# Moving the slots of the low weights by 128 bytes in a split-precision network kernel

## The chip, the cores and the metric

One core of a Trainium2 chip runs the whole program. The metric is the device time of one execution in microseconds (us). A core has TensorE (PE in the rows, its weight loads PEld), VectorE (DVE), ScalarE (ACT), GpSimd (POOL) and SyncE (SP), and an on-chip memory of 128 partitions (SBUF) that all of them read.

## What is computed

The reference is a network of two parts on 256 positions of 1024 features. The first part has two layers that mix three kinds of attention. The second has four layers, each of two feed-forward blocks with a mixer between them (a gated recurrence, an mLSTM or a windowed attention) and a gated addition behind. Nearly all of the arithmetic is in the products with weights; the feed-forward block, which occurs eight times, is the largest (D is 1024, D_FF is 2816):

```
h = x + 0.5 * swiglu(rmsnorm(x, g), w_gate_up, w_down)     # twice per layer, four layers
swiglu(x, gu, down) = (silu(x @ gate) * (x @ up)) @ down
```

All inputs are float32, and the products have to come near float32 precision.

## The kernel before

**Split precision.** Each float32 operand is written as a sum of a high part, rounded to the format in which TensorE multiplies at full rate (F32R), and a low part, the remainder. A product of weights and x is then three: high weights with high x (line 140), low weights with high x (line 141), high weights with low x (line 146). The weights are what TensorE holds (128x128), x is what it streams (256 columns).

```
140  pe.matmul(out, self.w_hi[:, s, j0:j0 + width], rhs_hi, start=start, ...)
141  pe.matmul(out, self.w_lo[:, s, j0:j0 + width], rhs_hi, start=False, ...)
146  pe.matmul(out, self.w_hi[:, s, j0:j0 + width], rhs_lo, start=False, stop=last, ...)
```

Lines 155, 156 and 160 are the same three with the roles exchanged: x is held, the weights are streamed.

**Chunks.** All weights are laid out as 781 chunks of 128x1024 float32, 4096 bytes per partition. SyncE loads a chunk into one of four slots of `w_raw` (line 80), ScalarE rounds it into one of six slots of `w_hi` (line 92), VectorE subtracts and writes the remainder into one of six slots of `w_lo` (line 100), TensorE uses it for eight (or more) tiles of 128 columns, that is 512 bytes per partition each. Semaphores order the four steps; the work of each engine is written out by hand, five chunks ahead of TensorE (AHEAD = NS - 1).

**Order of the products.** In a feed-forward block (`ffn`) the first tile takes line 140 and line 141 in turn for two chunks, then line 146 alone for a dozen products or more; `sum_squares` (line 370, four products of one column) stands between. All other tiles go 140, 141, 146 for each of the eight 128-column tiles. In the second tile two transposes (`rstd_rows`, line 410) come in between. TensorE loads the weights of a product while the product ahead of it is still streaming x.

**Where the operands lie.** The tensors lie one behind the other in the order of their allocation in `setup`, each of the large ones a multiple of 512 bytes long per partition; two tensors that nothing reads or writes stand between as pads:

```
757  k.w_hi = k.sb("w_hi", [P, NS, CH], F32R)
758  k.sb("low_apart", [P, LOW_APART])
759  k.w_lo = k.sb("w_lo", [P, NS, CH], F32R)
760  k.sb("x_apart", [P, X_APART])
761  k.xh = [k.sb(f"xn_hi{b}", [P, KD, S], F32R) for b in range(2)]
762  k.xl = [k.sb(f"xn_lo{b}", [P, KD, S], F32R) for b in range(2)]
```

The pads are 96 and 48 floats, 384 and 192 bytes. `xh`, `xl` and the split intermediate results `h_hi` and `h_lo` follow each other, so all that TensorE streams in lines 140, 141 and 146 has one phase modulo 512 bytes, and each slot and each 128-column tile of the weights has the phase of its tensor.

Of the kernel before, what the change touches and what calls it, by code (L numbers as in the profile page):

```python
# [18 lines left out]
FT = FF // P  # L19
CH = 1024  # L20
NS = 6
LOW_APART, X_APART = 96, 48
NR = 4
TURN = 12
WARM = 26
# [4109 lines left out]
```

## Time and profile before

| | us |
|---|---|
| median of 3 runs | 2413.33 |
| lowest and highest | 2412.53, 2420.59 |
| the profiled execution, its own time | 2411.01 |
| its span, first to last instruction | 2408.8 |

The busy share of TensorE is 100% of the span, of its weight loads 98%, of VectorE 72%, of ScalarE 55%, of GpSimd 4%; the DMA queue that loads the weights fills 52.3% of the DMA engines' time. The granted clock of TensorE is 1.00 of 2.4 GHz in the mean.

How to read it: a product's busy time reaches from its start to a modelled end, and the next one starts before that end, so busy time says little about the rate. The rate is the distance from one start to the next, which the timeline gives in steps of 0.01 us; over a run of products it can be told to a fraction of a nanosecond. A timeline row merges equal instructions that follow each other: its start is that of the first, its length runs to the end of the last, and xN is how many.

### The profile page before, as it was taken

The page shows a single profiled execution, that of the slowest core. Times are in us where ns is not written, and L with a number is a line of the kernel's source. Part 1 is how long each engine was busy: PE and PEld are TensorE (multiplying, and loading weights), DVE is VectorE, ACT ScalarE, POOL GpSimd, SP SyncE. Part 2 cuts the span into 40 slices and gives each one's busy share as a digit, 9 for nine tenths or more (in the row PEclk, how much of TensorE's full clock was granted, in tenths as well). Part 3 has the DMA queues.
Part 4 walks back from the last instruction along what each step waited for, and adds up shares of the span by engine and source line. Part 5 has one row for each costly group of instructions (what it writes and reads, how often), then busy time and mean ns, then how long its engine had stood idle before and what let it go on. Part 6 is the DMA issues. An engine that isn't in the chain of part 4 may idle for free.

```text
span 2408.8 us, 51817 instructions
## 1 busy us (share of the span) xinstructions
PE 2396.9 (100%) x20462; PEld 2367.8 (98%) x20462; DVE 1725.2 (72%) x2425; ACT 1317.2 (55%) x2019; POOL 90.1 (4%) x91
## 2 busy tenths in 40 slices
PE   9999999999999999999999999999999999999999
PEld 9999999999999999999999999999999999999999
DVE  8878867668776686667766776688667766877666
ACT  5756655447654464454644554466445544765444
POOL 1000000001100000000000000000000000220000
PEclk9999999999999999999999999999999999999999
DMA  7315327565365546545465566644665655535663
GB/s 270 116 63 173 123 79 227 190 195 164 120 196 194 190 158 221 194 164 194 146 204 191 178 199 195 196 133 136 198 195 180 201 192 192 164 126 185 197 195 124
DMA packets 115378, 418.86 MB, mean 174 GB/s; under 512 B 12832, under 2 KB 14112, under 8 KB 114976
## 3 DMA queue, kind: packets, MB, share of 16 engines
q1 hardware_dynamic: 114096, 412.40, 52.3%
q8 instruction: 109, 1.79, 0.3%
q0 software_dynamic: 560, 2.10, 0.3%
q10 hardware_dynamic: 576, 2.27, 0.3%
q14 instruction: 37, 0.30, 0.0%
HBM read 414.62 MB, written 2.10 MB: 173 GB/s over the span
## 4 chain that ended last, share of the span: by engine, by line
PE 94%; DVE 3%; ACT 2%; DMA 1%; issue 0%; ACTq 0%; SPq 0%; DVEq 0%
PE ps_gu L140 17%; PE ps_gu L146 17%; PE ps_gu L141 17%; PE ps_acc L140 8%; PE ps_acc L146 8%; PE ps_acc L141 8%; PE ps_acc L2740 1%; PE ps_acc L2298 1%; DVE w_lo L100 1%; PE ps_misc L140 1%; PE ps_gu L2334 1%; PE ps_misc L146 1%; PE ps_misc L141 1%; PE ps_sum L140 1%; PE ps_sum L146 1%; PE ps_sum L141 1%
## 5 line engine op out<-in xcount | busy, mean ns | idle before, releaser
L100 DVE TENSOR_TENSOR w_lo<-w_raw,w_hi 128x1024 fp32r<-128x1024 f32 x781 | 953.0, 1228 | 373.8 <-ACT w_hi L92 366.3
L140 PE MATMUL ps_gu<-xn_hi,w_hi 128*128 128x256 f32 x3832 | 1053.3, 279 | 1.7 <-DVE w_lo L100 0.8
L141 PE MATMUL ps_gu<-xn_hi,w_lo 128*128 128x256 f32 x3832 | 1044.9, 276 | 0.0
L92 ACT ACTIVATE w_hi<-w_raw 128x1024 fp32r<-128x1024 f32 x781 | 819.3, 1056 | 355.0 <-PE ps_gu L146 260.4
L146 PE MATMUL ps_gu<-xn_lo,w_hi 128*128 128x256 f32 x3832 | 1009.1, 276 | 0.0
L140 PEld LDWEIGHTS ps_gu<-xn_hi,w_hi 128*128 128x128 f32 x3832 | 719.3, 188 | 4.7 <-issue 2.3
L141 PEld LDWEIGHTS ps_gu<-xn_hi,w_lo 128*128 128x128 f32 x3832 | 719.4, 188 | 0.3
L146 PEld LDWEIGHTS ps_gu<-xn_lo,w_hi 128*128 128x128 f32 x3832 | 696.7, 188 | 0.0
L140 PE MATMUL ps_acc<-h_hi,w_hi 128*128 128x256 f32 x1496 | 414.4, 277 | 0.0
L146 PE MATMUL ps_acc<-h_lo,w_hi 128*128 128x256 f32 x1496 | 413.2, 276 | 0.0
L141 PE MATMUL ps_acc<-h_hi,w_lo 128*128 128x256 f32 x1496 | 413.2, 276 | 0.0
L527 ACT ACTIVATE silu<-ps_gu 128x256 f32<-128x256 f32 x176 | 67.9, 386 | 425.5 <-DVE ps_gu L555 425.5
L140 PEld LDWEIGHTS ps_acc<-h_hi,w_hi 128*128 128x128 f32 x1496 | 280.7, 188 | 0.4
L146 PEld LDWEIGHTS ps_acc<-h_lo,w_hi 128*128 128x128 f32 x1496 | 280.8, 188 | 0.0
L141 PEld LDWEIGHTS ps_acc<-h_hi,w_lo 128*128 128x128 f32 x1496 | 280.8, 188 | 0.0
L555 DVE TENSOR_TENSOR ps_gu<-ps_gu,rstd 128x512 f32<-128x512 f32 x176 | 123.0, 699 | 58.3 <-PE ps_gu L146 58.0
L559 DVE TENSOR_TENSOR h<-silu,ps_gu 128x256 f32<-128x256 f32 x176 | 74.1, 421 | 90.2 <-ACT silu L527 90.2
L140 PE MATMUL ps_acc<-xn_hi,w_hi 128*128 128x256 f32 x336 | 94.8, 285 | 0.7 <-DVE xn L3453 0.5
L141 PE MATMUL ps_acc<-xn_hi,w_lo 128*128 128x256 f32 x336 | 92.1, 277 | 0.0
L397 POOL TENSOR_TENSOR rstd_columns<-mean_square_columns,powers 128x2 f32<-128x2 f32 x17 | 18.2, 1068 | 1880.8 <-ACT mean_square_columns L383 1880.8
L146 PE MATMUL ps_acc<-xn_lo,w_hi 128*128 128x256 f32 x336 | 86.8, 277 | 0.0
L564 DVE TENSOR_TENSOR h_lo<-h,h_hi 128x256 fp32r<-128x256 f32 x176 | 74.0, 420 | 7.7 <-ACT h_hi L531 7.7
(472 smaller groups left out, 2638.4 us busy)
## 6 DMA issues: line engine op xcount, KB each, us to landing
w_raw<-in_w_dram SPq DMA_DIRECT2D x781, 512.0 KB, 4.0
const<-in_const_dram SPq DMA_DIRECT2D x1, 1216.0 KB, 8.5
distance_rows<-arena POOLq DMA_DIRECT2D x1, 1024.0 KB, 7.6
p_all<-distance_rows POOLq DMA_DIRECT2D x2, 512.0 KB, 5.5
p_all<-in_p_dram ACTq DMA_DIRECT2D x1, 1024.0 KB, 6.4
out_dram<-x_res SPq DMA_DIRECT2D x8, 128.0 KB, 1.9
x_res<-in_x_dram ACTq DMA_DIRECT2D x1, 512.0 KB, 6.7
x_res<-in_x_dram SPq DMA_DIRECT2D x1, 512.0 KB, 6.1
```

Source lines behind the costliest of these rows:

```text
L92: act.activation(self.w_hi[:, s, :], self.w_raw[:, r, :], ACT.Copy).then_inc(self.w_hi_ready.sem, 1)
L100: dve.tensor_tensor(self.w_lo[:, s, :], self.w_raw[:, c % NR, :], self.w_hi[:, s, :], ALU.subtract)\
L140: pe.matmul(out, self.w_hi[:, s, j0:j0 + width], rhs_hi, start=start, stop=False, skip_group_check=True)
L141: pe.matmul(out, self.w_lo[:, s, j0:j0 + width], rhs_hi, start=False, stop=False, skip_group_check=True)
L146: return pe.matmul(out, self.w_hi[:, s, j0:j0 + width], rhs_lo, start=False, stop=last, skip_group_check=True)
L527: act.activation(k.s[:, t % 2, :], k.ps_gu[t % 2][:, 0:S], ACT.Silu).then_inc(silu.sem, 1)
L555: dve.tensor_tensor(gu, gu, k.rstd[:, :].unsqueeze(1).to_broadcast([P, 2, S]), ALU.mult).then_inc(sc.sem, 1)
L559: dve.tensor_tensor(k.h[:, t % 2, :], k.s[:, t % 2, :], k.ps_gu[t % 2][:, S:2 * S], ALU.mult)\
L564: dve.tensor_tensor(k.h_lo[:, t % 2, :], k.h[:, t % 2, :], k.h_hi[:, t % 2, :], ALU.subtract)\
L2298: mm = pe.matmul(at_bank(acc01, n), four(Lm[lv % 2])[:, n, :], four(T)[:, n, :], start=(n % 4 == 0), stop=True, skip_group_check=True)
L2334: mm = pe.matmul(gub(n), four(U)[:, n, :], four(Y)[:, n, :], start=(n % 4 == 0), stop=True, skip_group_check=True)
L2740: mm = pe.matmul(ps[:, h * P:(h + 1) * P], lhs(h), rhs(h), start=(h == 0), stop=True, skip_group_check=True)
```

## The change

The pad ahead of the low weights grows from 384 to 512 bytes, the pad behind them shrinks from 192 to 64 bytes. The low weights move by 128 bytes, to the phase modulo 512 bytes of the high weights. The sum of the pads stays, and so does the address of all else. No instruction is changed but for the address of the low weights.

```diff
 CH = 1024
 NS = 6
-LOW_APART, X_APART = 96, 48
+LOW_APART, X_APART = 128, 16
 NR = 4
```

## Rows read from the trace of the kernel before

**Rows 1.** The page: span, clock digits of the 40 slices, chain by engine.
```profile
span 2408.8 us, 51817 instructions
...
PEclk9999999999999999999999999999999999999999
...
PE 94%; DVE 3%; ACT 2%; DMA 1%; issue 0%; ACTq 0%; SPq 0%; DVEq 0%
```

**Rows 2.** View of tile w_hi, line 140: duration ns min/median/max, first and last start.
```profile
L140 PE MATMUL ps_gu<-xn_hi,w_hi x3832: 276/276/469, 8.9 to 2404.2; 128*128 128x256 f32 x192
...
L140 PE MATMUL ps_acc<-h_hi,w_hi x1496: 276/276/387, 43.3 to 2381.3; 128*128 128x256 f32 x187
...
L140 PE MATMUL ps_sum<-xn_hi,w_hi x152: 276/281/473, 56.0 to 2169.8; 128*128 128x256 f32 x152
```

**Rows 3.** Windows: from:to, length, busy (xcount) of PE, PEld, DVE, ACT, POOL, PEclk, DMA.
```profile
695.80:864.20 168.40, 168.40 (x1488) 168.40 (x1487) 107.54 (x128) 79.00 (x107) 0.00 (x0) 1.00 0.60 197
...
377.50:544.00 166.50, 166.50 (x1471) 166.45 (x1469) 109.77 (x135) 78.17 (x105) 0.00 (x0) 1.00 0.61 196
sum 1344.80, PE 1344.80 PEld 1344.75 DVE 867.12 ACT 633.94 POOL 0.00; mean PE 168.10 PEld 168.09 DVE 108.39 ACT 79.24 POOL 0.00
```

**Rows 4.** Timeline of PE from 2385.3, and again from 2386.34: start, length, instruction, count.
```profile
2385.39 0.50 PE L370 MATMUL ps_sum<-ones,xn 128*128 128x1 f32 x4
...
2386.07 1.81 PE L146 MATMUL ps_gu<-xn_lo,w_hi 128*128 128x256 f32 x14
2387.72 0.28 PE L140 MATMUL ps_misc<-xn_hi,w_hi 128*128 128x256 f32 x1
```

**Rows 5.** Timeline of PE from 1080.3.
```profile
1080.33 1.98 PE L146 MATMUL ps_gu<-xn_lo,w_hi 128*128 128x256 f32 x16
1082.14 0.28 PE L140 MATMUL ps_acc<-xn_hi,w_hi 128*128 128x256 f32 x1
```

**Rows 6.** Timeline of PE from 2203.1, the start of a long stretch.
```profile
2203.13 0.38 PE L410 MATMUL ps_sum<-const,rstd_columns 128*128 128x128 f32 x2
...
2203.59 0.28 PE L146 MATMUL ps_gu<-xn_lo,w_hi 128*128 128x256 f32 x1
2203.70 0.28 PE L140 MATMUL ps_gu<-xn_hi,w_hi 128*128 128x256 f32 x1
2203.82 0.28 PE L141 MATMUL ps_gu<-xn_hi,w_lo 128*128 128x256 f32 x1
2203.93 0.28 PE L146 MATMUL ps_gu<-xn_lo,w_hi 128*128 128x256 f32 x1
```

**Rows 7.** Timeline of PE from 1583.9.
```profile
1584.03 0.58 PE L370 MATMUL ps_sum<-ones,xn 128*128 128x1 f32 x4
1584.47 0.36 PE L140 MATMUL ps_acc<-xn_hi,w_hi 128*128 128x256 f32 x1
1584.67 0.28 PE L141 MATMUL ps_acc<-xn_hi,w_lo 128*128 128x256 f32 x1
1584.78 0.28 PE L146 MATMUL ps_acc<-xn_lo,w_hi 128*128 128x256 f32 x1
1584.89 0.28 PE L140 MATMUL ps_acc<-xn_hi,w_hi 128*128 128x256 f32 x1
```

**Rows 8.** Timeline of PE from 171, in a mixer of the first part.
```profile
171.51 0.28 PE L141 MATMUL ps_gu<-xn_hi,w_lo 128*128 128x256 f32 x1
...
172.71 0.28 PE L141 MATMUL ps_gu<-xn_hi,w_lo 128*128 128x256 f32 x1
172.84 0.40 PE L146 MATMUL ps_sum<-xn_lo,w_hi 128*128 128x256 f32 x2
...
173.78 0.28 PE L140 MATMUL ps_sum<-xn_hi,w_hi 128*128 128x256 f32 x1
```

**Rows 9.** Views of lines 100 and 226: duration ns min/median/max, first and last start.
```profile
L100 DVE TENSOR_TENSOR w_lo<-w_raw,w_hi x781: 1200/1225/2322, 5.7 to 2393.2; 128x1024 fp32r<-128x1024 f32 x196
...
L226 DVE TENSOR_TENSOR xn<-xn x9: 1225/1225/1228, 15.1 to 2380.7; 128x1024 f32<-128x1024 f32 x9
```

## The prediction

> **What bounds the kernel now.** I read the page first, then the windows, then single products on the timeline. The chain that ended last is TensorE for 94% of the span [rows 1]. The 18,000 weight products (6,000 at each of lines 140, 141 and 146; of line 140's five rows, which count 3832, 1496, 336, 184 and 152, three stand in [rows 2]) make up nearly all of it. So a change pays or costs where it alters the distance from one product to the next, because nearly every nanosecond of that distance lies on the path.
>
> That distance has more than one value, and this is the reading on which everything rests. Eight long stretches, one in each feed-forward layer, hold 11,886 products in 1344.8 us: six hold 1488, one 1487 and one 1471; two are shown with the sum [rows 3]. 168.40 us over 1488 is 113.2 ns; two or three products at the edges belong to the neighbours, so I take 113.3 ns. I call it the **fast spacing**; the granted clock there is 1.00, the 2.4 GHz level. Elsewhere the same instruction, at the same width and the same granted clock (the page's digits of PEclk show the top level throughout [rows 1]), runs at a **slow spacing**: 14 products of line 146 start at 2386.07 and the next line follows at 2387.72, which is 1.65 us over 14, or 117.9 ns [rows 4]. The slow spacing is no wait for another engine: neither row names a releaser.
>
> The two spacings persist by themselves. The 16 products of [rows 5] are the same code as those of [rows 4] (line 146, high weights, low part of x), yet run from 1080.33 to 1082.14, 113.1 ns apart. One run began fast and stayed fast, the other began slow, after four short products, and stayed slow. The other runs of line 146 alone keep to the spacing they begin with as well.
>
> It changes elsewhere. [Rows 6] show the start of a long stretch: after two transposes (line 410) the products go slowly, two distances in 0.23 us from 2203.59 to 2203.82; line 141, whose weights are the **low** ones, starts at 2203.82, and from then on the distance is 0.11 us. That load of low weights (for line 141) ran while line 140 streamed x. In [rows 7] four short sums (line 370) precede line 140; the first load under it is again of low weights, line 141 follows 0.20 us later, and the next distances are already 0.11 us. In [rows 4] the same four short sums precede (2385.39), but the first load under a streaming product is of **high** weights, and the run stays slow. Same entry, other weights, other spacing.
>
> What differs between a load of high and of low weights is the address. By the allocations, x lies 64 bytes past the phase of the high weights modulo 512 and 192 bytes past that of the low ones (384 + 192 = 576, that is 64; and 192 from the low ones' end, which is a multiple of 512 from their start).
>
> **The change part by part.** No instruction, wait or transfer is added or removed. The pads keep their sum (144 floats), so x and all that lies behind it stay, and only the six slots of low weights move.
>
> *Loads of low weights.* They come to the phase against x that the high weights have now. A row of what such loads do exists: the runs of line 146. At that phase fast stays fast [rows 5] and slow stays slow [rows 4]. So the change takes away the load that leads from slow to fast, and after the first pause the products should remain at 117.9 ns. The rise is 117.9 − 113.3 = 4.6 ns; the rounding of [rows 4] (0.01 us over 14) gives 4.6 ± 0.7, and the eight products from 172.84 to 173.78, 117.5 ns apart [rows 8], give 4.2. I take 4.5.
> - Long stretches: 11,886 × 4.5 ns = 53.5 us. Each begins behind the transposes of line 410, an entry that is slow now [rows 6]. TensorE idles nowhere there, so all of it is on the path.
> - Outside: 18,000 − 11,886 = 6,114 products. Medians of 276 ns [rows 2], the duration that goes with the fast spacing, say that at least half of most groups are fast; ps_sum with 281 says less. I take half, 3,057 × 4.5 = 13.8 us. Bounds: nothing, if all of these are slow already or hidden by waits, and 27.5 us if all are fast.
> - Products that are slow now are hardly touched: from 117.5 or from 120.0 (the alternation of high and low loads ahead of it, 171.51 to 172.71 over ten [rows 8]) to 117.9; at most 3,057 × 2.1 = 6.4 us back. I take nothing, since most of them follow no such alternation.
>
> *VectorE.* Writing low weights (line 100) would have its two inputs and its output at one phase. An addition in place, 128x1024 with all operands at one phase, takes 1225 ns in the median (line 226), and so does line 100 [rows 9]. I take nothing; what hides a cost is the slack of VectorE, busy 107.54 of 168.40 us in a stretch [rows 3], so that even 60 us more per stretch would have to be exceeded. ScalarE reads w_raw and writes w_hi, both unmoved. Loads from memory go to w_raw, unmoved: nothing.
>
> *TensorE streaming low weights* (line 156, 152 products, where weights are the moving operand) is bounded by the same 2.1 to 4.5 ns per 256 columns, under 1.4 us either way; nothing.
>
> Sum: 53.5 + 13.8 = 67.3 us. On the profiled execution's own 2411.01 us that is 2478.3. The median of the three runs is 2413.33, 2.3 us (0.1%) above the profiled one; I leave the sum on the profiled one and give 2478. Its own range: with 4.2 ns, nothing outside and 6.4 us back, 43.5 us or 2455; with 4.9 ns and all of the outer 27.5 us, 85.7 us or 2497.
>
> **A rule against it.** The rows show TensorE at two spacings for one instruction with nothing to wait for [rows 4, 5]. The Trainium skill, page "SBUF — State Buffer", section "Who interferes with whom", gives TensorE two independent read ports, one for the moving operand and one for loading weights, and says that TensorE and ScalarE never wait on anyone. By that rule addresses change nothing and the time is that of the first rival below; the trace doesn't agree that nothing disturbs TensorE, since 113.3 and 117.9 ns stand side by side, but no row here shows that it is the address.
>
> **Rivals.**
> 1. *No change.* The spacing hangs on how a run was entered and on the order of the instructions, and the phase is beside the point: 2411 to 2413. For it: [rows 4, 5] show both spacings at one phase. Against it: [rows 4] and [rows 7] have the same entry and differ in the weights loaded.
> 2. *Faster.* At one phase for all loads, each pause ends in the fast spacing. Place: the first two loads behind a pause; it decides if the load of low weights, once at the high phase, leaves the sequence as line 141 leaves it in [rows 7]. Price: the slow half outside, 3,057 × 4.5 = 13.8 us, hence 2397. Against it: [rows 4], which is that very case.
> 3. *Slow in part.* Some of the eight stretches start fast (53.5 / 8 = 6.7 us each): with half of them and half of the outer term, 2445. The entry of [rows 6] being slow in the present kernel speaks against it.
> 4. *A slower spacing still*: 120.0 ns [rows 8] everywhere, 6.7 ns × 14,943 = 100 us, so 2511. Against it: those rows alternate high and low loads, which after the change no longer differ.
>
> **How the numbers follow.** Forecast 0.60, rival 1 0.13, rival 2 0.10, rival 3 0.12, rival 4 0.05. About 0.5% (12 us) is what a measurement of this kernel can tell from no change; of rival 2 some 0.02 falls inside that. Faster 0.08, same 0.15, slower 0.77. The range 2409 to 2497 leaves out rivals 2 and 4 and reaches down to rival 1.
>
> **What would show it.** In the profile of the changed kernel each long stretch should last about 175 us, with products 117 to 118 ns apart from its first pause to its end, durations near 279 in place of 276 ns at lines 140, 141 and 146 alike, and no new wait of TensorE; line 100 should stay near 1225 ns. Stretches of 168.4 us would prove the step on the loads wrong: then either phase doesn't matter (slow runs outside as before) or fast is the only state (no run at 118). A wait of TensorE on line 100 would make the VectorE step wrong.

## The result and the profile after

| | before | after |
|---|---|---|
| median of 4 runs, us | 2412.93 | 2474.46 |
| lowest and highest | 2411.59, 2420.59 | 2473.3, 2477.4 |
| the profiled execution, its own time | 2411.01 | 2473.30 |
| its span | 2408.8 | 2471.2 |

The kernel became slower: the ratio is 1.025, with a 95% interval of 1.0227 to 1.0273. The page of the changed kernel has the same number of instructions as before and the same clock digits. First the span, the busy times, the clock and the chain by engine (as in [rows 1]), then one group of the costliest (line, tile, count, busy us and mean ns, idle time before it and what ended it):

```profile
span 2471.2 us, 51817 instructions
...
PE 2461.4 (100%) x20462; PEld 2433.0 (98%) x20462; DVE 1725.6 (70%) x2425; ACT 1317.9 (53%) x2019; POOL 89.2 (4%) x91
...
PEclk9999999999999999999999999999999999999999
...
PE 97%; DVE 2%; ACT 1%; DMA 0%; issue 0%; ACTq 0%; DVEq 0%
...
L100 DVE TENSOR_TENSOR w_lo<-w_raw,w_hi 128x1024 fp32r<-128x1024 f32 x781 | 952.8, 1227 | 405.6 <-ACT w_hi L92 405.0
```

TensorE holds 97% of the chain where it held 94%, and its busy share is all of the span in both: a busy share can't show a loss of this kind. VectorE does the same work and only waits longer. Next the views of tile w_hi and, for lines 141 and 100, of w_lo (duration ns min/median/max, first and last start):

```profile
L140 PE MATMUL ps_gu<-xn_hi,w_hi x3832: 276/279/469, 9.6 to 2466.6; 128*128 128x256 f32 x192
...
L140 PE MATMUL ps_acc<-h_hi,w_hi x1496: 276/280/293, 43.3 to 2443.1; 128*128 128x256 f32 x187
...
L140 PE MATMUL ps_sum<-xn_hi,w_hi x152: 278/279/468, 56.1 to 2223.9; 128*128 128x256 f32 x152
```
```profile
L141 PE MATMUL ps_gu<-xn_hi,w_lo x3832: 276/279/284, 9.8 to 2466.7; 128*128 128x256 f32 x192
...
L100 DVE TENSOR_TENSOR w_lo<-w_raw,w_hi x781: 1198/1225/2320, 5.6 to 2455.1; 128x1024 fp32r<-128x1024 f32 x196
```

The median products took 276, 276 and 281 ns [rows 2]; now all groups stand at 279 or 280. Line 100 has its old 1225 ns [rows 9]. Two of the eight long stretches (window, length, busy and count of PE, PEld, DVE, ACT, POOL, granted clock, DMA share, GB/s) answer to [rows 3]:

```profile
707.50:882.70 175.20, 175.20 (x1490) 175.20 (x1490) 108.24 (x128) 78.63 (x105) 0.00 (x0) 1.00 0.57 187
...
2259.00:2434.20 175.20, 175.20 (x1490) 175.20 (x1489) 108.02 (x129) 78.36 (x106) 0.00 (x0) 1.00 0.59 188
```

The same work takes 175.2 in place of 168.4 us, at a granted clock of 1.00 in both. Two or three of the products that a window counts belong to its neighbours, as before, so the distance is 175.2 over 1487.5, or 117.8 ns. The start of such a stretch on the timeline answers to [rows 6]:

```profile
1711.84 0.38 PE L410 MATMUL ps_sum<-const,rstd_columns 128*128 128x128 f32 x2
1711.97 0.37 PE L140 MATMUL ps_gu<-xn_hi,w_hi 128*128 128x256 f32 x1
1712.18 0.28 PE L141 MATMUL ps_gu<-xn_hi,w_lo 128*128 128x256 f32 x1
1712.29 0.28 PE L146 MATMUL ps_gu<-xn_lo,w_hi 128*128 128x256 f32 x1
1712.41 0.28 PE L140 MATMUL ps_gu<-xn_hi,w_hi 128*128 128x256 f32 x1
1712.53 0.28 PE L141 MATMUL ps_gu<-xn_hi,w_lo 128*128 128x256 f32 x1
1712.65 0.28 PE L146 MATMUL ps_gu<-xn_lo,w_hi 128*128 128x256 f32 x1
...
1713.94 0.28 PE L141 MATMUL ps_gu<-xn_hi,w_lo 128*128 128x256 f32 x1
```

From 1712.29 to 1713.94 there are 14 products in 1.65 us, 117.9 ns each. Line 141 no longer leads over to 0.11 us, and nothing behind it does. The changed kernel still has some sequences at the fast spacing. This one starts with line 146 alone, passes into the mixed order, and ends at a pause:

```profile
1691.72 0.39 PE L146 MATMUL ps_gu<-xn_lo,w_hi 128*128 128x256 f32 x2
1691.95 0.62 PE L146 MATMUL ps_acc<-xn_lo,w_hi 128*128 128x256 f32 x4
1692.40 0.28 PE L140 MATMUL ps_gu<-xn_hi,w_hi 128*128 128x256 f32 x1
...
1708.98 1.14 PE L370 MATMUL ps_sum<-ones,xn 128*128 128x1 f32 x9
1709.98 0.36 PE L140 MATMUL ps_gu<-xn_hi,w_hi 128*128 128x256 f32 x1
```

Six products from 1691.72 to 1692.40 lie 113.3 ns apart, and so do those behind them up to the sums of line 370. Behind those sums, and again behind the transposes of the listing above, the products are slow. So at one phase for all loads either spacing keeps itself, and it changes at a pause. The pause can be short: in two of the eight stretches, near the end, slow products turn fast behind a single distance of 129 ns (at 1098.09 and 1613.69).

The longest waits of TensorE (waited for: total us, times, longest) all occur in the kernel before as well:

```profile
PE ps_misc L890 <- POOL ones L847: 1.2, 1, 1.2
PE ps_sum L140 <- ACT xn_hi L1237: 1.1, 2, 0.6
...
PE ps_gu L140 <- DVE w_lo L100: 0.8, 1, 0.8
```

Where the 62.4 us went can be summed from the starts in the two traces, distance by distance. I call here a sequence of over 1,000 weight products without any other product between them long; there are eight, which reach a little beyond the stretches of [rows 3].

| distances between neighbouring starts on TensorE | before | after | rise, us |
|---|---|---|---|
| in the eight long sequences, 12,702 | 1443.3 us | 1496.4 us | +53.1 |
| other weight products, below 130 ns | 5,029, 578.2 us | 5,048, 592.6 us | +14.4 |
| other weight products, 130 ns and more | 145, 35.6 us | 126, 30.0 us | −5.6 |
| all other neighbours, 2,585 | 346.2 us | 346.7 us | +0.6 |

The rises add up to 62.4 us, the whole difference of the spans. Of the second row's distances 3,538 were at most 115 ns before and 477 are after.

### The profile page after: what moved, and what is told of

Its sections match the earlier page's. It is cut to its first block, busy times and chain, and to the rows that moved or that the text cites. A ratio compares the mean times of both kernels' runs of the same rounds, so it can differ in the third digit from the quotient of the medians.

```text
span 2471.2 us, 51817 instructions
## 1 busy us (share of the span) xinstructions
PE 2461.4 (100%) x20462; PEld 2433.0 (98%) x20462; DVE 1725.6 (70%) x2425; ACT 1317.9 (53%) x2019; POOL 89.2 (4%) x91
## 4 chain that ended last, share of the span: by engine, by line
PE 97%; DVE 2%; ACT 1%; DMA 0%; issue 0%; ACTq 0%; DVEq 0%
PE ps_gu L140 18%; PE ps_gu L141 18%; PE ps_gu L146 18%; PE ps_acc L140 9%; PE ps_acc L141 9%; PE ps_acc L146 9%; PE ps_acc L2740 1%; PE ps_acc L2298 1%; PE ps_misc L140 1%; PE ps_misc L141 1%; PE ps_misc L146 1%; PE ps_gu L2334 1%; PE ps_sum L140 1%; PE ps_sum L141 1%; PE ps_sum L146 1%; PE ps_sum L370 1%
## 5 line engine op out<-in xcount | busy, mean ns | idle before, releaser
L100 DVE TENSOR_TENSOR w_lo<-w_raw,w_hi 128x1024 fp32r<-128x1024 f32 x781 | 952.8, 1227 | 405.6 <-ACT w_hi L92 405.0
L140 PE MATMUL ps_gu<-xn_hi,w_hi 128*128 128x256 f32 x3832 | 1064.2, 281 | 0.8 <-DVE w_lo L100 0.8
L141 PE MATMUL ps_gu<-xn_hi,w_lo 128*128 128x256 f32 x3832 | 1057.5, 279 | 0.0
L146 PE MATMUL ps_gu<-xn_lo,w_hi 128*128 128x256 f32 x3832 | 1019.5, 279 | 0.0
```

Of the source, the lines that this page charges most:

```text
L100: dve.tensor_tensor(self.w_lo[:, s, :], self.w_raw[:, c % NR, :], self.w_hi[:, s, :], ALU.subtract)\
L146: return pe.matmul(out, self.w_hi[:, s, j0:j0 + width], rhs_lo, start=False, stop=last, skip_group_check=True)
```

## The experiments

What the profile leaves open is which property of the address matters. The **theory** of the prediction is that a load of weights at another phase against x than the loads before it ends the slow spacing, and that equal phases leave each spacing as it is. The rivals are: equality itself, or line 100's writes at an equal phase, costs the time; any interruption of the sequence would bring the fast spacing back; and, as finer forms of the theory, only one certain phase helps, or any two unlike ones do. One more rival can't be told apart by these runs: that x has no part in it, and only the distance in bytes between the phases of successive weight loads counts. Phases are given here as the number of bytes by which x lies past that of a weight tensor modulo 512: "64/192" means 64 for the high and 192 for the low weights, which is the kernel before; 64/64 is the changed one. An edit is shown against the changed kernel, or against another run where the text says so. Unless a median is named, a time is that of one run, beside the kernel before on the same chip; the kernel before ran from 2411.51 to 2421.35 us in 15 runs, so a few microseconds between single runs tell nothing.

**Another equal phase.** Only the second pad differs, so x moves by 128 bytes against both: 192/192.

```diff
-LOW_APART, X_APART = 128, 16
+LOW_APART, X_APART = 128, 48
```

> Low and high weights share one phase, as in the changed kernel, but x lies 192 bytes past it and not 64 (the pad behind the low weights is 192 bytes; x and what lies behind it move by 128). Theory A, the phase of a load against the streamed x decides: all loads are now as the low ones were before, the ones that led from slow to fast, so the long stretches run at 113.3 ns and the time is 2395 to 2415. Theory B, it is the equality of the two phases that hurts, wherever x lies (VectorE writing low weights at the phase it reads from, or TensorE's loads following each other at one phase): 117.8 ns and 2470 to 2480.

It took 2463.05 us (before: 2411.78). One window of a long stretch:

```profile
710.00:860.00 150.00, 150.00 (x1276) 150.00 (x1275) 92.08 (x108) 67.03 (x91) 0.00 (x0) 1.00 0.58 190
```

That is 150 us over about 1,274, 117.7 ns: slow. So 192 as such is no fast phase, and theory A as written for this run fell: being like the former low loads is not enough. Theory B had the long stretches right but not the time, which lies below its range. The kernel is some 11 us quicker than the changed one: 3,482 of its distances are at 113 or 114 ns, 3,006 of them outside the long sequences, where the changed kernel has 562 in all, 456 of them outside. Some pauses end differently at this phase; what lies behind x moved with it, so this run doesn't show which operand makes the difference.

**Four loads at an unlike phase.** The changed kernel gets four more products in the third tile of each of the eight feed-forward blocks, whose results are discarded. Their weights are columns 96 to 223 of a slot of low weights, 384 bytes into it, so that these four loads, and they alone, have 192 against x.

```diff
                     if t == 1 and n == 1 and j == 2 and k.inner:
                         k.inner.turned(pe)
+                    if t == 2 and n == 0 and j < 4:
+                        pe.matmul(k.ps_misc[:, 0:S], k.w_lo[:, c % NS, 96:96 + P], k.xn_hi[:, j, :], start=True, stop=True, skip_group_check=True)
```

> The changed kernel plus four discarded products in the third tile of each feed-forward block (32 in all), whose weights are taken 384 bytes further into a slot of low weights, the phase that low weights had before. They cost 32 x 0.115 = 3.7 us. Theory A (phase of the load decides, and a spacing lasts until the next pause): they bring each long stretch to 113.3 ns from its third tile on, about 1430 products x 8 x 4.4 ns = 50 us back: 2420 to 2435. Theory B (the equality of the two tensors' phases, or VectorE's writes): nothing but their cost, 2475 to 2482. Theory C (the extra products disturb the order, any product would do): as theory A, and the same in the next run.

2431.65 us (before: 2411.78). A window of a long stretch, and the timeline around the first added products of a block (line 506 there):

```profile
712.00:872.00 160.00, 160.00 (x1414) 160.00 (x1413) 101.45 (x120) 73.43 (x98) 0.00 (x0) 1.00 0.60 197
```
```profile
709.11 0.28 PE L141 MATMUL ps_acc<-h_hi,w_lo 128*128 128x256 f32 x1
...
710.05 0.28 PE L506 MATMUL ps_misc<-xn_hi,w_lo 128*128 128x256 f32 x1
...
710.39 0.28 PE L146 MATMUL ps_gu<-xn_lo,w_hi 128*128 128x256 f32 x1
710.50 0.28 PE L506 MATMUL ps_misc<-xn_hi,w_lo 128*128 128x256 f32 x1
710.62 0.28 PE L140 MATMUL ps_gu<-xn_hi,w_hi 128*128 128x256 f32 x1
...
712.09 0.28 PE L146 MATMUL ps_gu<-xn_lo,w_hi 128*128 128x256 f32 x1
```

Ahead of the first added product there are 8 distances in 0.94 us, 117.5 ns. Behind it, from 710.39 on, 15 products in 1.70 us are 113.3 ns, and the window gives the same: 160 us over about 1,412. In all eight blocks the spacing changes at the first or second of the added products. All eight stretches are fast, though every other load in them is at the equal phase of the changed kernel. Thirty-two added products gave back about 43 us (2474.46 − 2431.65).

**The same four at the equal phase.** Against the run before only the columns differ (the rest of the line is left out): 0 to 127, so these loads have 64 against x like all others.

```diff
-... k.w_lo[:, c % NS, 96:96 + P], ...
+... k.w_lo[:, c % NS, 0:P], ...
```

> As the run before, but the four discarded products take their weights at the phase of all the others. Theory A: all loads are alike, so the stretches stay at 117.8 ns: 2475 to 2482. Theory B: the same. Theory C (any extra product shakes the sequence out of the slow spacing): 2420 to 2435.

2479.84 us (before: 2411.78).

```profile
716.00:876.00 160.00, 160.00 (x1361) 160.00 (x1360) 97.80 (x116) 71.36 (x96) 0.00 (x0) 1.00 0.57 188
```
```profile
714.02 0.28 PE L506 MATMUL ps_misc<-xn_hi,w_lo 128*128 128x256 f32 x1
...
715.90 0.28 PE L141 MATMUL ps_gu<-xn_hi,w_lo 128*128 128x256 f32 x1
```

16 products in 1.88 us, 117.5 ns: slow, in all eight. The two kernels have the same instructions, order and waits; the address of four loads in each block makes 48.2 us. That is the cleanest pair of this study: it excludes that any added product ends the slow spacing, and also that line 100's writes or the equality of the bulk's phases set it, since both are the same in the two.

**Unlike by 256 bytes.** Low weights 256 bytes from the phase of the high ones, x in its place: 64/320.

```diff
-LOW_APART, X_APART = 128, 16
+LOW_APART, X_APART = 64, 80
```

> The kernel before with the low weights 256 bytes ahead of the phase of the high ones in place of 128; x stays 64 bytes past the high ones, so it lies 320 past the low ones. Theory A in its plain form (any low phase unlike the high one breaks the slow spacing): long stretches at 113.3 ns and 2400 to 2420. Theory A in its narrow form (192 bytes between low weights and x is what gives the exit): the stretches stay slow or take a third spacing, 2440 to 2500. Theory B: 2405 to 2420, since the phases differ.

2477.41 us (before: 2411.78).

```profile
710.00:870.00 160.00, 160.00 (x1361) 160.00 (x1360) 98.85 (x116) 72.64 (x98) 0.00 (x0) 1.00 0.58 188
```

All slow, as at equal phases. Unlike modulo 512 is not enough, and 256 bytes apart counts as equal.

**Three more places of the low weights, x in its place.** Only the two pads differ (32 and 112, 112 and 32, 16 and 128): 64/448, 64/128 and 64/0.

```diff
-LOW_APART, X_APART = 128, 16
+LOW_APART, X_APART = 32, 112
```

> Low weights 128 bytes behind the phase of the high ones in place of 128 ahead (pads 128 and 448 bytes; x stays 64 past the high ones, so x is 448 past the low ones modulo 512). Theory A2, phases count modulo 256 bytes, because 256 apart behaved like equal: 448 is 192 modulo 256, the same as the kernel before, so 2408 to 2418 with the long stretches at 113.3 ns. Theory A1, modulo 512, 192 being the one distance with an exit: the slow spacing stays, 2470 to 2480.

64/448 took 2412.56 us (before: 2410.82):

```profile
698.00:858.00 160.00, 160.00 (x1414) 160.00 (x1414) 102.30 (x121) 75.55 (x103) 0.00 (x0) 1.00 0.61 197
```

Fast, 113.3 ns, as the kernel before: 448 does what 192 does, its like modulo 256.

```diff
-LOW_APART, X_APART = 128, 16
+LOW_APART, X_APART = 112, 32
```

> Low weights 64 bytes ahead of the phase of the high ones, x 128 past the low ones. Theory A2 (modulo 256, any distance that is unlike gives an exit): 2400 to 2425. Theory A1 (only 192 does): 2465 to 2480.

64/128 took 2462.68 us (before: 2410.82). Windows from two of its stretches:

```profile
690.00:850.00 160.00, 160.00 (x1363) 160.00 (x1363) 102.71 (x126) 75.52 (x105) 0.70 (x1) 1.00 0.59 192
...
480.00:540.00 60.00, 60.00 (x522) 60.00 (x521) 36.38 (x43) 27.14 (x36) 0.00 (x0) 1.00 0.59 192
```

The first holds about 117.6 ns; the second, 60 us over about 519.5, 115.5 ns. That is a third spacing, which no other run holds over a long stretch; on the timeline 12 products from 420.01 to 421.40 give 115.8. The stretches take turns: the first, third, fifth and seventh hold about 115.7 ns, the others 117.7. The fast spacing is not reached, and the time lies outside the ranges of both A2 and A1.

```diff
-LOW_APART, X_APART = 128, 16
+LOW_APART, X_APART = 16, 128
```

> Low weights 64 bytes behind the phase of the high ones, that is at the phase of x itself. Theory A2: as the run before, 2400 to 2425, unless streaming and loading at one phase costs time of its own, then above 2480. Theory A1: 2465 to 2480.

64/0 took 2478.02 us (before: 2410.82).

```profile
720.00:880.00 160.00, 160.00 (x1361) 160.00 (x1360) 96.66 (x114) 71.47 (x95) 0.00 (x0) 1.00 0.58 189
```

Slow everywhere in the mean. Single distances vary more, from 113 to over 122 ns, so the phases do act, but the mean stays at 117.8. A2's range for this run was missed. So the form "any two unlike phases" falls as well: of the five places of the low weights with x 64 past the high ones, 192 and 448 are fast, 64, 320 and 0 are slow, 128 is in between. Told without x: the low weights 128 bytes from the high ones, modulo 256, are fast; equal ones are slow; 64 bytes apart is slow in one direction and in between in the other.

**The phases exchanged.** 192 for the high weights, 64 for the low ones. Here x and what lies behind it move, too.

```diff
-LOW_APART, X_APART = 128, 16
+LOW_APART, X_APART = 32, 16
```

> Roles exchanged: x 192 past the high weights and 64 past the low ones. Theory A2: the sequence has two loads at 192 for one at 64, the loads are unlike, so there is an exit: 2400 to 2425. If it is the step from a load at 192 to one at 64 that ends the slow spacing, this has it once in three as well, and the time is that of the kernel before, 2405 to 2418. If it needs the high weights at 64, the time is like the shared 192, 2455 to 2480.

2408.16 us (before: 2410.82). The start of a long stretch:

```profile
694.12 0.38 PE L410 MATMUL ps_sum<-const,rstd_columns 128*128 128x128 f32 x2
...
694.46 0.28 PE L141 MATMUL ps_gu<-xn_hi,w_lo 128*128 128x256 f32 x1
694.57 0.28 PE L146 MATMUL ps_gu<-xn_lo,w_hi 128*128 128x256 f32 x1
694.69 0.28 PE L140 MATMUL ps_gu<-xn_hi,w_hi 128*128 128x256 f32 x1
694.80 0.28 PE L141 MATMUL ps_gu<-xn_hi,w_lo 128*128 128x256 f32 x1
```

After the same two transposes as in [rows 6] the distances come down within a few products. In the trace they are 117, 115 to 116, 114 to 115, 114, 113 behind the first one, with little difference to the kernel before. In this one run it was quicker than the kernel before, so it was measured eleven times.

> The kernel of the run before (x 192 past the high weights, 64 past the low ones) once more, in five rounds. Theory A2: the same products as before the change, with about 750 instead of 1,700 of them at the slow spacing by the trace of the single look, some 1,000 x 4.5 ns = 4 us less: 2405 to 2410 against 2411 to 2414, a ratio of 0.997 to 0.999. If the single look was chance: 1.000.

The median of 11 runs is 2408.22 us (2405.53 to 2409.13), that of the kernel before in 15 runs 2412.87. The ratio is 0.9976, with a 95% interval of 0.9967 to 0.9985: this is the quickest version, by 0.24%, which a few runs couldn't tell. The slowest of its runs is below the fastest of the kernel before (2411.51). Counted as in the table above, 4,435 of the distances outside the long sequences are at most 115 ns, where the kernel before has 3,538. These 897 × 4.5 ns would be 4.0 us, near the 4.7 us between the medians. The two traces bear out only a part of that, since their spans differ by 2.3 us: the weight products outside the long sequences take 3.6 us less and those inside 1.6 us less, but all other neighbours take 2.9 us more. A window of a long stretch shows what it showed before, 113.3 ns:

```profile
698.00:858.00 160.00, 160.00 (x1415) 160.00 (x1414) 102.63 (x121) 76.05 (x102) 0.00 (x0) 1.00 0.61 195
```

**From equal 192, four loads at 64.** The other direction: pads of 128 and 48 floats, all at 192/192, and the four discarded products with weights 128 bytes into the slot, hence 64 against x.

```diff
-LOW_APART, X_APART = 128, 16
+LOW_APART, X_APART = 128, 48
...
+                    if t == 2 and n == 0 and j < 4:
+                        pe.matmul(k.ps_misc[:, 0:S], k.w_lo[:, c % NS, 32:32 + P], k.xn_hi[:, j, :], start=True, stop=True, skip_group_check=True)
```

> All weights at 192 (the first experiment, 2463) plus the four discarded products per block, now with weights 128 bytes into a slot, so that their loads lie at 64. Theory A2, any change between 64 and 192 among the loads ends the slow spacing, whichever of the two is the usual one: long stretches fast from the third tile on, and pauses outside partly fast already: 2410 to 2430. If only a load at 192 ends it: 2463 to 2468.

2423.05 us (before, median: 2412.87), 40 us below the same phases without them (2463.05).

```profile
708.00:858.00 150.00, 150.00 (x1326) 150.00 (x1325) 95.29 (x112) 69.07 (x92) 0.00 (x0) 1.00 0.61 195
```

All eight stretches hold 113.3 ns; one of them was fast ahead of the added products already (383.43), and the other seven turn fast at them. So neither 64 nor 192 is the fast phase; a step between them is what helps, in both directions.

**One load in place of four.** The changed kernel with the first of the four discarded products alone, at 192 (the edit against the run with four).

```diff
-                    if t == 2 and n == 0 and j < 4:
+                    if t == 2 and n == 0 and j == 0:
```

> The changed kernel with one discarded product per block in place of four. If one load at 192 is enough: 2425 to 2435, as with four. If the exit needs two of them in a row of the right order, as the ordinary sequence has it behind a pause, it stays at 2473 to 2478, or some stretches turn fast and others not (6.5 us each).

2449.70 us (before, median: 2412.87). Two neighbouring stretches:

```profile
715.00:865.00 150.00, 150.00 (x1326) 150.00 (x1325) 95.19 (x111) 68.61 (x91) 0.00 (x0) 1.00 0.61 197
925.00:1075.00 150.00, 150.00 (x1276) 150.00 (x1275) 92.36 (x109) 68.26 (x92) 0.00 (x0) 1.00 0.61 196
```

The first is fast, the second slow, and so in turn: the second, fourth, sixth and eighth of the eight stretches are fast, the others slow. A single load can do it, but doesn't always. The time agrees: eight added products make 2474.46 + 0.9, and four stretches of 1,427 products behind the added one give back 4 × 1,427 × 4.5 ns = 25.7 us, so 2449.7. That it fits so closely is chance: the same sum for four loads at 192, 2474.46 + 3.7 − 8 × 1,427 × 4.5 ns, gives 2426.8, and 2431.65 was measured.

## Why the prediction was right

**The reading of two spacings** held: a change of address alone moved the long stretches from one to the other. The steps on it can be taken one by one.

*The loads of low weights.* This was the step that decided, and for the long stretches it is shown rather than argued now: at one phase fast stays fast and slow stays slow (the two timelines of the changed kernel), the long stretches stay slow from their first pause (all eight), and four loads at another phase in each block end that (2431.65 against 2479.84 us for the same instructions). That it is the phase and not the tensor is shown as well: exchanging the phases gives a fast kernel too.

The evidence for it was weaker than the prediction says. [Rows 7] are an exception. In the trace of the kernel before there are thirteen places where line 140 follows the sums of line 370. Two turn fast (at 1083.91 and 1584.47, that of [rows 7]); the other eleven, with the same lines and the same loads, stay near 118.6 ns up to the next transposes. One of them, on the timeline of the kernel before:

```profile
692.07 0.58 PE L370 MATMUL ps_sum<-ones,xn 128*128 128x1 f32 x4
692.52 0.36 PE L140 MATMUL ps_gu<-xn_hi,w_hi 128*128 128x256 f32 x1
692.72 0.28 PE L141 MATMUL ps_gu<-xn_hi,w_lo 128*128 128x256 f32 x1
...
694.26 0.28 PE L146 MATMUL ps_gu<-xn_lo,w_hi 128*128 128x256 f32 x1
694.38 0.38 PE L410 MATMUL ps_sum<-const,rstd_columns 128*128 128x128 f32 x2
```

From 692.72 to 694.26 there are 13 distances in 1.54 us, 118.5 ns each, though every third load is of low weights at their own phase. So a load at another phase can end the slow spacing, as it does behind the transposes in [rows 6], and need not. "Same entry, other weights, other spacing" was no proof against the first rival, because the same entry with the same weights comes out both ways; that the conclusion held for all eight stretches was in part luck.

*Long stretches*, forecast at 53.5 us. 175.20 against 168.40 us [rows 3], with two windows' counts of 1490 and 1488, is 4.4 ns a product; times 11,886 that is 52.3 us, and the table's 53.1 us for 12,702 distances say 4.2 ns with each stretch's entry in it.

*Outside*, forecast at 13.8 us. The rows of the table outside the long sequences make 9.3 us (+14.4, −5.6 and +0.6, rounded); in the forecast's own division, which counts some 816 distances of those sequences as outside, it is 62.4 − 52.3 = 10.1 us. In the table 3,538 − 477 = 3,061 distances left the fast spacing, where I had taken 3,057. That they agree is luck: I took half of 6,114, and the table has 5,174 weight distances outside, of which 68% were fast before. The medians of [rows 2] could not tell this, since their groups hold the long stretches too.

The term that I had mis-sized is what slow products would get back. I took nothing, with 6.4 us as its bound. Both traces hold the same products in the same order, so the weight distances outside can be compared one by one. The 3,195 that left the fast spacing cost 14.2 us; the 297 that had 120 to 129 ns gave back 1.6 us; the 145 of 130 ns and more gave back 3.4 us. The alternation of [rows 8] did end (the same ten distances are 117.7 ns after the change), but most of what came back lies in the distances of 130 ns and more, for which the prediction had no term.

*VectorE, ScalarE, line 156* at nothing: line 100 has 1225 ns in both, VectorE's idle time before it rose from 373.8 to 405.6 us and no wait of TensorE is new. That they wait because TensorE is slower fits this, but no run tests it.

The sum was 67.3 us against 62.4 us of span: the measured parts are both below the forecast, by 1.2 and 3.7 us, which is small beside the range.

**The rivals.** *No change* fell: its supporting rows, two spacings at one phase, were true, but the address decides which one a long stretch gets. The Trainium skill, page "SBUF — State Buffer", section "Who interferes with whom", gives TensorE independent read ports for the moving operand and for weight loads and says that it never waits on anyone. The prediction drew from this that addresses change nothing, and that is not borne out here: with the same instructions and an unchanged clock, 128 bytes make 2.5%. Whether one of these ports waits, no run shows. *Faster* and *120 ns everywhere* did not come: none of the eight windows of the changed kernel is fast or near 120 ns, and of the 297 distances of 120 to 129 ns outside the long sequences 64 are left. *Slow in part* did not come at 64/64, but its mechanism exists: with one added load four of the eight stretches are fast. That the changed kernel had none was not safe to infer from one entry.

**What stays open.** Whether the place of x has a part in it: in every kernel with fast long stretches some loads lie 128 bytes, modulo 256, from the others, and x lies at 64 and 192 against them; no run keeps this distance with x elsewhere. Why a given pause ends slow or fast (64/64 and 192/192 differ mainly there), why one load at another phase ends the slow spacing in some places and not in others, why phases of 0 and 128 behave as they do beside 64, and what part of the memory has a period of 256 bytes. Steps finer than 64 bytes and other phases of the raw weights were not tried.

## What to carry to other kernels

Where TensorE is busy throughout, read the distance from start to start on the timeline and count its values; a busy share of 100% hid 2.5% here. Where each product loads new weights, try phases 128 bytes apart, modulo 256, for the tensors from which weights are loaded (in this kernel 64 and 192 against what is streamed; other places of x were not tried at that distance), and keep pads where they are until the distance has been looked at. Before you restructure an order that falls into a slow spacing behind pauses, try the cheaper thing: move one tensor by 128 bytes. And before you rest a prediction on one entry in a trace, find all entries of the same kind and count how each comes out.

## What the hardware showed that was not expected

- One form of product at one clock has at least two lasting spacings, 113.3 and 117.8 ns, and the sequence keeps whichever it has over more than 1,400 products; in one placement (64/128) a third one, near 115.6 ns, lasts too.
- A few loads decide: four products per block, 32 in some 18,000, make 48 us depending on their address alone. One per block is enough in four of the eight stretches.
- A load at another phase doesn't always end the slow spacing: in the kernel before, eleven of thirteen sequences behind the sums of line 370 stay near 118.6 ns with unlike loads.
- As far as two places show, the period in bytes is 256 and not 512: 320 acts as 64 (2477.41 us), 448 as 192 (2412.56 us).
- The direction of a step of 128 bytes doesn't matter (2431.65 and 2423.05 us, each some 40 us below its own kernel without the four loads).
